# Expert results accumulated into one table row per token, instead of stored in two rows and added later

## The diff under test

The table has one row per token. Each of the 14 scatters adds to what the row holds, and a token's two experts can meet in it, so each scatter waits until the one before has landed. The scatters use the gather's indices; the matmuls and VectorE operations that made other ones go. The table is added to `x1` by four transfers. The fills with zeros are halved. In the last stage ScalarE squares by halves of 512 columns, the two sums are joined by one more VectorE operation per pair of blocks, a square root is evaluated ahead of them, and the last block's product and store are made in two halves. One step of `add_last` for block 2 is moved up.

```diff
-        y_dram = dram("y_dram", (2 * S, D), F32)
-        over_dram = dram("over_dram", (2 * S, D), F32)
+        y_dram = dram("y_dram", (S, D), F32)
+        over_dram = dram("over_dram", (S, D), F32)
...
             for table in (y_dram, over_dram):
-                for t in range(2 * NB):
+                for t in range(NB):
...
-            def scatter_rows(table, src, index, done):
+            def add_rows(table, src, index, done):
                 pool.indirect_dma_start(out=table[:, :], out_offset=bass.IndirectOffsetOnAxis(ap=index, axis=0),
-                                        in_=src, in_offset=None, bounds_check=2 * S - 1, oob_is_err=False
-                                        ).then_inc(done, 16)
+                                        in_=src, in_offset=None, bounds_check=S - 1, oob_is_err=False,
+                                        compute_op=ALU.add).then_inc(done, 16)
 
             def scatter_expert(e):
                 pool.wait_ge(y_done, e + 1)
-                scatter_rows(y_dram, y_sb[:, e % 2, :], dst_i[:, e:e + 1], y_out[e % 2])
+                if e > 0:
+                    pool.wait_ge(y_out[(e - 1) % 2], 16 * ((e - 1) // 2 + 1))
+                add_rows(y_dram, y_sb[:, e % 2, :], ids[:, e:e + 1], y_out[e % 2])
...
             for i in range(NB):
-                add_table(y_dram, i, 0, first_in[i])
-            for i in range(NB):
-                pool.wait_ge(first_in[i], 16)
-                add_table(y_dram, i, 1, second_in[i])
+                add_table(y_dram, i, table_in[i])
...
+            act.activation(sil[:, 1, 0:NB], fstat[:, 1, :], ACT.Sqrt)
             for pair in range(2):
                 for i in (2 * pair, 2 * pair + 1):
-                    act.wait_ge(added, 2 * i + 2)
-                    act.activation(h2[:, i, :], x1[:, i, :], ACT.Square, accum_out=fstat[:, 4, i:i + 1]
-                                   ).then_inc(nsq_done, 1)
+                    for half in range(2):
+                        cs = slice(512 * half, 512 * half + 512)
+                        act.wait_ge(added, 2 * i + half + 1)
+                        act.activation(h2[:, i, cs], x1[:, i, cs], ACT.Square,
+                                       accum_out=fstat[:, 4 + 4 * half, i:i + 1]).then_inc(nsq_done, 1)
...
-                dve.wait_ge(nsq_done, 2 * pair + 2)
-                dve.tensor_scalar(fstat[:, 5, b], fstat[:, 4, b], 1.0 / D, EPS, ALU.mult, ALU.add).then_inc(nvar_ready, 1)
+                dve.wait_ge(nsq_done, 4 * pair + 3)
+                link(dve.tensor_scalar(fstat[:, 5, b], fstat[:, 4, b], 1.0 / D, EPS, ALU.mult, ALU.add))
+                dve.wait_ge(nsq_done, 4 * pair + 4)
+                dve.scalar_tensor_tensor(out=fstat[:, 5, b], in0=fstat[:, 8, b], scalar=1.0 / D, in1=fstat[:, 5, b],
+                                         op0=ALU.mult, op1=ALU.add).then_inc(nvar_ready, 1)
...
-            last_rows(2)
-            last_rows(3)
+            last_rows(2, 0, D)
+            last_rows(3, 0, D // 2)
+            last_rows(3, D // 2, D)
...
+            pe.wait_ge(e_tp_free, 3 * NE)
+            add_last(2, 0)
             pe.wait_ge(last_lo, 4)
-            add_last(0, 1)
-            add_last(1, 1)
-            pe.wait_ge(e_tp_free, 3 * NE)
-            for i in (2, 3):
-                add_last(i, 0)
+            for i in range(NB - 1):
                 add_last(i, 1)
+            add_last(3, 0)
+            add_last(3, 1)
```

More of the change, by code:

```diff
@@ L435, in build @@
         ovint = sb(ffn, "ovint", [P, NOV + 1], I32)
-        dst_i = sb(ffn, "dst_i", [P, NT], I32)
         lane = sb(ffn, "lane", [P, P])
@@ L443, in build @@
         slot_i = sb(ffn, "slot_i", [P, 2, 2 * NB], I32)
-        second = sb(ffn, "second", [P, NB, NT], BF16)
         ids = sb(ffn, "ids", [P, NT], I32)
@@ L471, in build @@
          rt_act, rt_dve, g_folded, masked,
-         logits_mm, lg_centered, lg_exp, sel_ready, pos_mm, onehot_ready, ids_mm, ids_ready, dst_mm, dst_ready, ov_ready, filled,
+         logits_mm, lg_centered, lg_exp, sel_ready, pos_mm, onehot_ready, ids_mm, ids_ready, ov_ready, filled,
          w_parted, w_mm, w_ready, onehots, last_hi, last_lo, added_mm, added,
@@ L477, in build @@
              "rt_act rt_dve g_folded masked "
-             "logits_mm lg_centered lg_exp sel_ready pos_mm onehot_ready ids_mm ids_ready dst_mm dst_ready ov_ready filled "
+             "logits_mm lg_centered lg_exp sel_ready pos_mm onehot_ready ids_mm ids_ready ov_ready filled "
              "w_parted w_mm w_ready onehots last_hi last_lo added_mm added "
@@ L486, in build @@
         y_out = [sem(f"y_out{i}") for i in range(2)]
-        first_in = [sem(f"first_in{i}") for i in range(NB)]
-        second_in = [sem(f"second_in{i}") for i in range(NB)]
+        table_in = [sem(f"table_in{i}") for i in range(NB)]
         w_in_v = w_in[0].rearrange("(k p) n -> p k n", p=P)
@@ L748, in _ @@
                     sp.dma_start(mraw[2].rearrange("p (k n) -> p k n", n=D), src).then_inc(v_in, 16)
-            for i in range(NB):
+            for i in range(NB - 1):
                 sp.wait_ge(fin_dve, i + 1)
                 sp.dma_start(out_v[i], gained_rows(i)).then_inc(out_done, 16)
-            sp.wait_ge(out_done, 16 * NB)
+            for half in range(2):
+                cs = slice(512 * half, 512 * half + 512)
+                sp.wait_ge(fin_dve, NB + half)
+                sp.dma_start(out_v[NB - 1][:, cs], gained_rows(NB - 1)[:, cs]).then_inc(out_done, 16)
+            sp.wait_ge(out_done, 16 * (NB + 1))
         @block.gpsimd
@@ L864, in gather_rows, with add_table @@
                                         bounds_check=S - 1, oob_is_err=False).then_inc(done, 16)
-            def scatter_rows(table, src, index, done):
+            def add_rows(table, src, index, done):
                 pool.indirect_dma_start(out=table[:, :], out_offset=bass.IndirectOffsetOnAxis(ap=index, axis=0),
-                                        in_=src, in_offset=None, bounds_check=2 * S - 1, oob_is_err=False
-                                        ).then_inc(done, 16)
+                                        in_=src, in_offset=None, bounds_check=S - 1, oob_is_err=False,
+                                        compute_op=ALU.add).then_inc(done, 16)
             def scatter_expert(e):
                 pool.wait_ge(y_done, e + 1)
-                scatter_rows(y_dram, y_sb[:, e % 2, :], dst_i[:, e:e + 1], y_out[e % 2])
-            def add_table(table, i, c, done):
-                t0 = S * c + P * i
-                pool.dma_start(x1[:, i, :], table[t0:t0 + P, :], accum_op=ALU.add).then_inc(done, 16)
+                if e > 0:
+                    pool.wait_ge(y_out[(e - 1) % 2], 16 * ((e - 1) // 2 + 1))
+                add_rows(y_dram, y_sb[:, e % 2, :], ids[:, e:e + 1], y_out[e % 2])
+            def add_table(table, i, done):
+                pool.dma_start(x1[:, i, :], table[P * i:P * i + P, :], accum_op=ALU.add).then_inc(done, 16)
             for e in range(NE):
@@ L883, in _ @@
                 if e == 3:
-                    pool.wait_ge(dst_ready, 1)
-                    pool.wait_ge(filled, 16 * 8 * NB)
+                    pool.wait_ge(filled, 16 * 4 * NB)
                 if e >= 4:
@@ L904, in _ @@
                     pool.wait_ge(v_ev, 2 * j + 2)
-                    scatter_rows(over_dram, y_sb[:, 0, :], dst_i[:, NE + j:NE + j + 1], v_out)
+                    add_rows(over_dram, y_sb[:, 0, :], ids[:, NE + j:NE + j + 1], v_out)
                 pool.wait_ge(v_out, 16 * NOV)
                 pool.wait_ge(added, 2 * NB)
[L908 to L911, removed]
+                for i in range(NB):
+                    add_table(over_dram, i, v_added)
         @block.scalar
@@ L1205, in _ @@
                     act.activation(sil[:, 0, :], bank[0][:, 0:EH], ACT.Silu).then_inc(v_sil, 1)
-                act.wait_ge(v_added, 32 * NB)
+                act.wait_ge(v_added, 16 * NB)
+            act.activation(sil[:, 1, 0:NB], fstat[:, 1, :], ACT.Sqrt)
             for pair in range(2):
                 for i in (2 * pair, 2 * pair + 1):
-                    act.wait_ge(added, 2 * i + 2)
-                    act.activation(h2[:, i, :], x1[:, i, :], ACT.Square, accum_out=fstat[:, 4, i:i + 1]
-                                   ).then_inc(nsq_done, 1)
+                    for half in range(2):
+                        cs = slice(512 * half, 512 * half + 512)
+                        act.wait_ge(added, 2 * i + half + 1)
+                        act.activation(h2[:, i, cs], x1[:, i, cs], ACT.Square,
+                                       accum_out=fstat[:, 4 + 4 * half, i:i + 1]).then_inc(nsq_done, 1)
                 act.wait_ge(nvar_ready, pair + 1)
@@ L1621, in _ @@
             dve.tensor_scalar(ids[:, :], bank[3][:, 0:nt], float(EMPTY), None, ALU.add).then_inc(ids_ready, 1)
-            dve.tensor_scalar(second[:, :, :], in_tile[:, NB:2 * NB, :], float(S), None, ALU.mult
```

(27 more changed lines are left out.)

## The program it belongs to

```python
# 512 tokens, 1024 wide; 16 experts in 4 groups; each token uses 2 experts of one group
combine = grp_weight[:, :, None] * within            # weight of each expert for each token
out = jnp.zeros_like(xt)
for g in range(N_GROUPS):
    e = slice(g * EXPERTS_PER_GROUP, (g + 1) * EXPERTS_PER_GROUP)
    a = jnp.einsum('td,edh->teh', xt, w_exp_gate[e])
    u = jnp.einsum('td,edh->teh', xt, w_exp_up[e])
    hid = (jax.nn.silu(a) * u * combine[:, g, :, None]).astype(xt.dtype)
    out = out + jnp.einsum('teh,ehd->td', hid, w_exp_down[e])
# afterwards x = x + out, and
y = xf * lax.rsqrt(jnp.mean(xf * xf, axis=-1, keepdims=True) + RMS_EPS)
return (y * g.astype(jnp.float32)).astype(x.dtype)
```

## Where the time went without the edit

| what | value |
|---|---|
| time, median of 3 | 746.63 us (746.3 to 747.99) |
| the profiled execution | 747.3 us, span 745.5 us |
| busy, share of the span | PE 93%, DVE 57%, ACT 48%, POOL 17% |
| 630 to 660 us (expert rounds) | PE busy 30.00 of 30 us, granted clock 1.00, DMA share 0.95, 359 GB/s |
| last matmul of the kernel starts | 723.23 us, takes 0.39 us |
| scatters `y_dram<-y_sb`, last two issued | 695.53 and 705.14 us |
| stores of the result | 4, 512 KB each, 2.7 us to landing |

### Its profile

The page is one execution under the profiler, slowest core; times in us unless marked ns, Lnnn a source line. Parts: engine busy times, 40 slices in busy tenths (PEclk is TensorE's granted clock), DMA queues, the critical chain, the costliest instruction groups (busy, mean ns, idle before and its releaser), DMA issues.

```text
span 745.5 us, 10244 instructions
## 1 busy us (share of the span) xinstructions
PE 690.9 (93%) x3531; PEld 555.7 (75%) x3531; DVE 422.1 (57%) x861; ACT 360.0 (48%) x609; POOL 125.1 (17%) x155
## 2 busy tenths in 40 slices
PE   2999999999999999999999999999988999999970
PEld 1786876766868888887888788778846888887850
DVE  4513755731444645555345533454277999999945
ACT  5333554520433444344334232333356999999922
POOL 6650000000000000002121111142211222222130
PEclk9999999999899999999999999999999999999995
DMA  8595320043411031210212122362768999999395
GB/s 284 129 404 189 105 65 1 2 127 116 138 58 57 1 100 57 85 57 1 86 57 100 57 65 91 115 223 76 286 262 295 409 372 341 365 353 364 121 175 164
DMA packets 64053, 118.40 MB, mean 159 GB/s; under 512 B 10539, under 2 KB 40334, under 8 KB 64004
## 3 DMA queue, kind: packets, MB, share of 16 engines
q1 hardware_dynamic: 55232, 95.20, 37.0%
q0 software_dynamic: 8032, 20.42, 8.5%
q10 hardware_dynamic: 740, 2.15, 0.7%
HBM read 105.73 MB, written 19.92 MB: 169 GB/s over the span
## 4 chain that ended last, share of the span: by engine, by line
PE 84%; DMA 5%; DVE 4%; ACT 3%; issue 3%; POOL 0%; DVEq 0%; SPq 0%; ACTq 0%; POOLq 0%
PE bank L1782 21%; PE bank L1784 21%; PE bank L1783 21%; PE bank L1922 5%; PE bank L1895 3%; PE bank L1910 3%; DMA x<-y_dram 3%; PE bank L2015 2%; PE bank L2122 2%; DMA xm<-in_x 1%; PE bank L1890 1%; PE bank L1962 1%; PE bank L1891 1%; ACT raw_c L1158 1%; PE bank L2061 1%
## 5 line engine op out<-in xcount | busy, mean ns | idle before, releaser
L1782 PE MATMUL bank<-hT_hi,w_hi 128*128 128x512 f32 (+1 forms) x384 | 155.0, 404 | 0.7 <-DVE w_lo L1401 0.5
L1784 PE MATMUL bank<-hT_hi,w_lo 128*128 128x512 f32 (+1 forms) x384 | 151.0, 393 | 0.0
L1783 PE MATMUL bank<-hT_lo,w_hi 128*128 128x512 f32 (+1 forms) x384 | 150.8, 393 | 0.0
L1401 DVE TENSOR_TENSOR w_lo<-raw,w_hi 128x1024 fp32r<-128x1024 f32 (+2 forms) x68 | 81.4, 1198 | 120.5 <-ACT w_hi L1030 120.4
L1030 ACT ACTIVATE w_hi<-raw 128x1024 fp32r<-128x1024 f32 (+2 forms) x68 | 67.2, 990 | 44.9 <-PE bank L1784 37.5
L1782 PEld LDWEIGHTS bank<-hT_hi,w_hi 128*128 128x128 f32 (+1 forms) x384 | 72.3, 188 | 17.1 <-DVE w_lo L1401 1.0
L1784 PEld LDWEIGHTS bank<-hT_hi,w_lo 128*128 128x128 f32 (+1 forms) x384 | 72.0, 188 | 16.7
L1783 PEld LDWEIGHTS bank<-hT_lo,w_hi 128*128 128x128 f32 (+1 forms) x384 | 72.3, 188 | 14.7
L1054 ACT ACTIVATE prob<-prob,negmax 128x128 f32<-128x128 f32 (+1 forms) x80 | 44.9, 561 | 68.1 <-DVE negmax L1360 67.7
L1360 DVE CUSTOM_DVE_ANT_0 prob<-bank,master 128x128 f32<-128x128 f32 (+1 forms) x80 | 39.1, 489 | 62.1 <-PE bank L1891 22.7
L814 POOL TENSOR_SCALAR master<-dist 128x512 f32<-128x512 f32 x10 | 14.9, 1492 | 312.6 <-DVE negmax L1360 312.6
(11 more groups left out here) (327 smaller groups left out, 1360.9 us busy)
## 6 DMA issues: line engine op xcount, KB each, us to landing
raw<-in_w_in SPq DMA_DIRECT2D x22, 1024.0 KB, 6.8
raw_c<-in_w_exp_down SPq DMA_DIRECT2D x10, 512.0 KB, 8.0
raw<-in_w_exp_gate SPq DMA_DIRECT2D x9, 512.0 KB, 5.5
raw<-in_w_exp_up SPq DMA_DIRECT2D x9, 512.0 KB, 12.1
y_dram<-zeros POOLq DMA_DIRECT2D x16, 256.0 KB, 7.2
over_dram<-zeros POOLq DMA_DIRECT2D x16, 256.0 KB, 11.2
raw<-in_cmp_w SPq DMA_DIRECT2D x4, 1024.0 KB, 5.3
raw<-in_w_out SPq DMA_DIRECT2D x4, 1024.0 KB, 5.1
```

What stands on the lines that cost most here:

```text
L1401: dve.tensor_tensor(piece_split(w_lo, a), piece_raw(a), piece_split(w_hi, a).bitcast(F32), ALU.subtract).then_inc(lo_done, 1)
L1782: pe.matmul(out_, a_hi, b_hi, start=start, stop=False)
L1783: pe.matmul(out_, a_hi, b_lo, start=False, stop=False)
L1784: return pe.matmul(out_, a_lo, b_hi, start=False, stop=stop)
```

## On the chip

The edit cost 0.53% of the run time.

The changed kernel took 751.57 us (median of 20 runs, 746.02 to 754.08) against 747.22 us before (20 runs, 744.24 to 751.06): the ratio is 1.0053, 95% interval 1.004 to 1.0066, so it is slower by about 4 us. The profiled execution took 752.3 us with a span of 750.5 us; before it was 747.3 and 745.5. PE is TensorE, DVE VectorE, ACT ScalarE, POOL GpSimd; the granted clock is a share of TensorE's full clock.

The account below looks back on a forecast made before the run. It took PE to bound the expert rounds and transfers the end: 10.4 us gained, less 1.3 for the last scatter and 0.2 for the tail, about 9 us less, giving 737.6 us, between 735.3 and 742.0.

Parts of the forecast that it names:

- The gain: After the rounds, at the table additions: without the second four, the last table arrives 10.4 us earlier.
- The last scatter's landing: At the last expert's scatter: now reading, adding and writing, it lands after about 4.5 us instead of 3.2, costing 1.3 us.
- The wait for the scatter before costs nothing as long as a scatter lands within the round: In the expert rounds: waiting is free within the 9.6 us round; scatters take 7.5 to 8.4 us under the weight stream.
- My way to a slower time: Expert rounds: accumulating scatters take 15 us or more, gathers come late, PE idles, end near 765 us; slower: 0.05.
- Through the expert rounds the PE is the limit: Between 630 and 660 us: PE busy 30.00 of 30 us, DMA engines at a share of 0.95.
- The tail: Last landing to end, 12.6 us, nearly unchanged: small DVE operations cost 0.2 us each, halved product and store return 0.6.
- The one-hot matmuls lie in time in which other things are waited for, and bring nothing: One-hot matmuls taken away: their time is hidden behind other waits, so removal gains nothing.

## Review

### Why the prediction was wrong

I predicted 737.6 us, 9 us faster; the kernel took 751.57 us against 747.22, slower by 0.5%.

**The main cause.** The scatters were turned from storing into accumulating ones, and that costs more than the four table additions bring. With the change complete except that the scatters store, the kernel took 738.95 us; with the scatters accumulating, 751.57. In the kernel before, making the scatters accumulate and nothing else gave a ratio of 1.014 (1.0123 to 1.0156), 758.32 us. In the changed kernel the price has two parts on the chain of waits: an accumulating scatter takes longer to land, which the wait from scatter to scatter adds up to 10.2 us over 13 steps, and the last one of them lands 3.3 us later ahead of the table additions; together, 13.5 us, they eat the 10.6 us won there. A third part lies beside that chain and comes out as soon as the wait is loosened: an accumulating scatter slows the weight stream, whose lead runs out (20.22 MB of weights between 600 and 680 us with the accumulating scatters in the kernel before, against 24.08 without).

**The gain: right.** Taking away the second four table additions was to bring 10.4 us. From the last scatter's landing to the last table the trace shows 14.0 us instead of 24.5. With plain scatters the kernel took 738.95 us, against 737.6 predicted, but that is in part luck: the 1.3 us for an accumulating last scatter did not apply there, the first expert's result came 2.8 us late in its trace (28.7 us from the first gather to the first scatter instead of 25.9), and its end was set by TensorE's last matmuls as much as by the tables: no addition waited for a table, and the last table came 0.1 us before its addition began.

**The last scatter's landing: under-sized.** I put it at 4.5 us, from 3.2. It took 6.53 us, so 3.3 us more instead of 1.3.

**"The wait for the scatter before costs nothing as long as a scatter lands within the round": this step failed.** I took the landing times of the plain scatters, 7.5 to 8.4 us, for the accumulating ones, though I had just raised the last one's by 40%, and left out the time to the next issue. They landed after 9.4 us in the median (6.5 to 10.2). To that comes 0.7 us from landing to the next issue, so the period is 10.2 us against 9.4 us of the rounds. 0.8 us does not look like much, but 13 steps make 10.2 us: the last scatter was issued at 716.89 us where before it was at 705.14 (the other 1.5 us were there at the first scatter). My way to a slower time wanted scatters of 15 us or more; the edge lay at 8.7 us. A chain with a fixed period only has to be longer than the round by a little. With the scatters going to two tables in turn, so that each waits only for the one two experts back, the kernel took 747.38 us; the second table was not added to the result.

**"Through the expert rounds the PE is the limit": true of the kernel before, but with no margin that I had measured.** The DMA engines stood at a share of 0.95 beside it, and I treated what the accumulating scatters take of them as free. Between 600 and 680 us GpSimd's queue took 14.5% of the DMA engines for 4.34 MB with plain scatters, and 19.4% for 4.01 MB in the changed kernel; the weights moved 21.47 MB instead of 24.08. With the accumulating scatters in the kernel before it was 20.5% for 4.18 MB and 20.22 MB of weights: results came every 9.3 us until 660 us and then every 10 to 12 us, because the lead in the buffers was used up; ScalarE waited 11.5 us in all for weight loads after 600 us. Leaving out some 15% of the weights of each later expert brought the two-table kernel from 747.38 to 742.32 us. The weights lost more than the scatters took: with the accumulating scatters in the kernel before, 11.3 points of the engines' time against 6.0, and the rest went unused. Why is not shown. That an accumulating scatter also reads the row, as the prediction has it, shows in no byte count. The changed kernel, the one with plain scatters, the kernel before, and the kernel before with accumulating scatters, in this order:

```profile
HBM read 103.63 MB, written 15.73 MB: 159 GB/s over the span
HBM read 103.63 MB, written 15.73 MB: 162 GB/s over the span
HBM read 105.73 MB, written 19.92 MB: 169 GB/s over the span
HBM read 105.73 MB, written 19.92 MB: 165 GB/s over the span
```

What is shown is the added time, of landing and of the DMA engines. What happens when two accumulating scatters that can meet in a row do not wait for each other no run here shows.

**The tail: a small miss.** My terms for it, 0.4 us of added operations and 0.6 us given back, would give 0.2 us back; the sum counted 0.2 us as a cost. The two added VectorE operations cost 0.4 us, and storing the last block in halves brought nothing: from the end of VectorE's last product to the end of the span it is 3.1 us in both traces, whether the last store has 512 or 256 KB. The tail grew by 0.5 us.

**"The one-hot matmuls lie in time in which other things are waited for, and bring nothing": the step failed, though not in the time.** Without these 20 small matmuls the granted clock was 0.50 between 564 and 567 us, and PE did 9 matmuls instead of 19 in those 3 us. The first expert's result came about 2.4 us later. With them put back the clock was 1.00 in that stretch and the kernel took 751.7 us, no better within an interval of some 2 us to either side, though the profiled span was 1.9 us shorter. Everything behind hangs on that first result, so some 2 us are probably in the time of the changed kernel and of the one with plain scatters; that is an estimate from the traces, and no median shows it.

**What stays open.** Why an accumulating scatter lands later and holds the DMA engines longer: no run takes its parts asunder. Its price of 12.6 us does not split into fixed shares either. Going to two tables gave 4.2 us with all weights loaded and 5.4 us with fewer; loading fewer weights gave 3.8 us with one table and 5.1 us with two; the last 3.4 us, to the kernel with plain scatters, are about the later landing of the last scatter.

### What to carry to other kernels

An accumulating scatter cost more here than a storing one (9.1 to 9.5 us to landing against 7.5, 20.5% of the DMA engines for 4.18 MB against 14.5% for 4.34): price such a transfer by its landing time and by the share of DMA engines it takes beside the streams that run with it, and not by its bytes. Where one step of a chain waits for the step before in every round, compare the period (landing plus the time to the next issue) with the round; every tenth of a microsecond above it is multiplied by the number of rounds, and here 9.4 + 0.7 us against 9.4 us ate a gain of 10 us. An engine that is 100% busy beside DMA engines at 95% can be two limits, and a buffer's lead can hide the second one for some rounds (here, with accumulating scatters in the kernel before, results came every 9.3 us until 660 us and then every 10.3 to 12.5 us), so look at the last rounds and not at the first.

### What the runs showed of the hardware that I had not expected

- An indirect scatter that adds landed 9.1 to 9.5 us after issue (medians of the runs, most of it beside the weight stream), where a plain one took 7.5 us; with the stream over, 6.0 to 7.0 us against 3.2. GpSimd's own instruction took 1.6 us instead of 1.0 at the least.
- Megabyte for megabyte GpSimd's queue held the DMA engines for 40 to 50% longer (20.5% of 16 engines for 4.18 MB with accumulating scatters in the kernel before, 21.5% for 4.37 MB with two tables, against 14.5% for 4.34 MB). The whole traffic fell from 357 GB/s in the kernel before to 310 in both of these kernels (600 to 690 us), and the engines' busy share from 0.95 to 0.91.
- With 20 small matmuls (23 columns each, 0.8 us of PE time) ahead of the first expert, the granted clock between 564 and 570 us was 1.00 in all three profiles; without them it was 0.50 to 0.64 in all five, and in the changed kernel PE did 9 matmuls between 564 and 567 us instead of the 19 with them put back.
